# An eight-core transformer block in float32: the order of the last 4 MB of modulation weights, and the layout of the first small loads

## The diff under test

The conditioning vectors and the per-feature columns, which were two loads that write few bytes in each of 128 partitions, become one load of 16 rows of 3,584 bytes; TensorE transposes it into PSUM, and ScalarE reads it there. `ada_rows` loses its last four chunks. Their 4 MB come as `ada_gate` (three chunks of 1 MB) and `ada_gate_end` (two of 0.5 MB), issued by SyncE after slot 60 of the gathers has landed, and TensorE multiplies them with the broadcast silu of the condition, straight into rows, with bias and gain rows from a small load of two rows (`late_rows`). All 64 slots are gathered whole; the short tensors of indices and the matmuls that only keep TensorE occupied (`WARM`) are gone. The sum over slots is held in one bank of 512 columns. The output is stored in columns 0 to 447 and 448 to 511 of each partition.

```diff
--- before.py
+++ after.py
@@ -58,6 +58,8 @@
     COL_AT[_k] = _n
     _n += _w
 NCOLS = _n
+SMALL_N = 16
+SMALL_W = 1 + -(-NCOLS // SMALL_N)
 
 
 TABLES = {"rot_cos": LT * ROPE // 2, "rot_sin": LT * ROPE, "rot_q": 3 * ROPE // 2}
@@ -80,8 +82,7 @@
 
 
 _ORDER = ("ada_mix*6 ada_rows ada_mix*2 ada_rows*2 w_lora ada_rows w_gate*2 uq*2 w_gate uk w_gate ada_rows w_gate*2 ada_rows "
-          "w_gate*2 ada_rows w_poolx*4 uv w_pool ada_rows w_out*2 ada_rows w_out*2 ada_rows*3 wq*8 "
-          "ada_rows*4")
+          "w_gate*2 ada_rows w_poolx*4 uv w_pool ada_rows w_out*2 ada_rows w_out*2 ada_rows*3 wq*8")
 
 
 def _stream():
@@ -101,9 +102,12 @@
 
 X_BEFORE = [1, 2, 4, 5]
 ROUTE_BEFORE = [0, 4, 16, 32]
-AT_ONCE = SLOTS - 6
-LAST = 2
-WARM = {s: 4 for s in range(SLOTS - 9, SLOTS - 4)} | {SLOTS - 4: 3, SLOTS - 3: 3}
+BEHIND = SLOTS - 4
+GATES = 3
+ENDS = 2
+GATE_W = 2 * P
+END_W = GATE_W // ENDS
+FRONT = D // 2 - END_W // 2
 
 
 def _use_count(at):
@@ -161,16 +165,14 @@
...
-        cond = sb("cond", [P, KC, 2])
         silu = sb("silu", [P, KC, QUARTER])
...
-        modf_raw = sb("modf_raw", [P, 4 * KC])
-        modf = sb("modf", [P, 4 * KC])
+        modf_raw = sb("modf_raw", [P, 3 * KC])
+        modf = sb("modf", [P, 3 * KC])
         gcol_mix = sb("gcol_mix", [P, KC])
-        gcol_ffn = sb("gcol_ffn", [P, KC])
...
@@ -182,12 +184,13 @@
...
-        o_ss = sb("o_ss", [P, 2])
+        o_ss = sb("o_ss", [P, 1])
...
+        small = Region(sb.at)("small", [SMALL_N, SMALL_W * P])
         hf_tok = sb("hf_tok", [P, D])
...
@@ -292,12 +295,13 @@
...
         x_mid_tok = y_tok
-        idx_last = [[sb(f"idx_last{s}_{n}", [P, 1], U32) for n in range(2)] for s in range(LAST)]
-        idx_side = [sb(f"idx_side{n}", [P, 1], U32) for n in range(2)]
-        gcol_row = sb("gcol_row", [P, D // 2])
-        gcol_diag = Region(START)("gcol_diag", [P, KC, P])
+        gain_row = sb("gain_row", [P, D // 2])
         assert sb.at <= LATE_END
 
+        sb = Region(START)
+        late_rows = sb("late_rows", [P, P + D])
+        silu_gate = sb("silu_gate", [P, KC, OWN])
+        assert sb.at <= START_END
         sb = Region(RING_AT)
         RING = (arena_bytes - RING_AT) // (4 * CHUNK)
         ring = [sb(f"ring{b}", [P, CHUNK]) for b in range(RING)]
@@ -335,8 +339,8 @@
 
         rows_loaded, rows_spread, rows_copied = map(sem, ("rows_loaded", "rows_spread", "rows_copied"))
         silu_cleared, ident_ready, fold_ready = map(sem, ("silu_cleared", "ident_ready", "fold_ready"))
-        cond_in, cols_in, table_in, keys_in, kv_w_in = map(
-            sem, ("cond_in", "cols_in", "table_in", "keys_in", "kv_w_in"))
+        small_in, table_in, keys_in, kv_w_in = map(sem, ("small_in", "table_in", "keys_in", "kv_w_in"))
+        small_turned, cols_ready = sem("small_turned"), sem("cols_ready")
...
@@ -375,15 +379,13 @@
...
-        gcol_ready, gdiag_ready, final_rows_done, final_rows_ready = map(
-            sem, ("gcol_ready", "gdiag_ready", "final_rows_done", "final_rows_ready"))
+        late_in, silu_gate_ready = sem("late_in"), sem("silu_gate_ready")
+        final_rows_done, final_rows_ready = sem("final_rows_done"), sem("final_rows_ready")
+        gate_in = [sem(f"gate_in{n}") for n in range(GATES + ENDS)]
+        gate_rows_done = sem("gate_rows_done")
...
-        idx_last_ready, idx_side_ready = sem("idx_last_ready"), sem("idx_side_ready")
-        v_last_in = [sem(f"v_last_in{n}") for n in range(LAST - 1)]
-        v_side_in = [sem(f"v_side_in{n}") for n in range(2)]
...
-        acc_left = sem("acc_left")
         o_sq_ready, o_sum_done, o_std_ready, out_ready, out_stored = map(
             sem, ("o_sq_ready", "o_sum_done", "o_std_ready", "out_ready", "out_stored"))
 
@@ -421,8 +423,15 @@
                 wait_free(sp, at)
                 w = a[name].shape[2]
                 sp.dma_start(ring[at % RING][:, 0:w], a[name][i]).then_inc(ring_in[at % RING], 16)
-            for n in range(2):
-                w = slice(n * D // 4, (n + 1) * D // 4)
+            sp.wait_ge(rows_in[BEHIND % RING], 16 * (BEHIND // RING + 1))
+            for n in range(GATES):
+                wait_free(sp, NCH + SLOTS + n)
+                sp.dma_start(ring[(NCH + SLOTS + n) % RING][:, :], a["ada_gate"][n]).then_inc(gate_in[n], 16)
+            wait_free(sp, NCH + SLOTS + GATES)
+            for n in range(ENDS):
+                w = slice(n * KC * END_W, (n + 1) * KC * END_W)
+                sp.dma_start(ring[(NCH + SLOTS + GATES) % RING][:, w], a["ada_gate_end"][n]).then_inc(gate_in[GATES + n], 16)
+            for n, w in ((0, slice(0, FRONT)), (1, slice(FRONT, D // 2))):
                 sp.wait_ge(out_ready, n + 1)
                 sp.dma_start(out[:, w], x_mid_tok[:, w]).then_inc(out_stored, 16)
             sp.wait_ge(out_stored, 32)
@@ -472,52 +481,28 @@
                 at = NCH + s
                 if s == SLOTS // 2:
 
-                    pool.wait_ge(gcol_ready, 1)
-                    g.tensor_tensor(gcol_diag[:, :, :], ident[:, :].unsqueeze(1).to_broadcast([P, KC, P]),
-                                    gcol_ffn[:, :].unsqueeze(2).to_broadcast([P, KC, P]), ALU.mult).then_inc(gdiag_ready, 1)
+                    g.tensor_copy(silu_gate[:, :, :], silu[:, :, 0:1].to_broadcast([P, KC, OWN])).then_inc(silu_gate_ready, 1)
                 if s % 8 == 0:
                     pool.wait_ge(idx_ready, s // 8 + 1)
                 wait_free(pool, at)
-                if s >= SLOTS - LAST:
-                    continue
                 g.indirect_dma_start(out=ring[at % RING][:, :], out_offset=None, in_=a["experts"],
                                      in_offset=bass.IndirectOffsetOnAxis(ap=idx[:, s:s + 1], axis=0),
                                      ).then_inc(rows_in[s % RING], 16)
-
-            halves = a["experts"].rearrange("e (t d) -> (e t) d", t=2)
-            pool.wait_ge(idx_last_ready, 2 * LAST)
-            for l in range(LAST):
-                s = SLOTS - LAST + l
-                g.indirect_dma_start(out=ring[(NCH + s) % RING][:, 0:D], out_offset=None, in_=halves,
-                                     in_offset=bass.IndirectOffsetOnAxis(ap=idx_last[l][0][:, :], axis=0),
-                                     ).then_inc(rows_in[s % RING], 16)
-            for l in range(LAST - 1):
-                s = SLOTS - LAST + l
-                g.indirect_dma_start(out=ring[(NCH + s) % RING][:, D:2 * D], out_offset=None, in_=halves,
-                                     in_offset=bass.IndirectOffsetOnAxis(ap=idx_last[l][1][:, :], axis=0),
-                                     ).then_inc(v_last_in[l], 16)
-            quarters = a["experts"].rearrange("e (t d) -> (e t) d", t=4)
-            pool.wait_ge(idx_side_ready, 2)
-            for side in range(2):
-                at = D + side * D // 2
-                g.indirect_dma_start(out=ring[(NCH + SLOTS - 1) % RING][:, at:at + D // 2], out_offset=None, in_=quarters,
-                                     in_offset=bass.IndirectOffsetOnAxis(ap=idx_side[side][:, :], axis=0),
-                                     ).then_inc(v_side_in[side], 16)
 
         @block.scalar
         def _(act):
             step = Steps(act, act_step)
             f = nc.scalar.activation
 
-            act.dma_start(cond[:, :, :], a["cond"]).then_inc(cond_in, 16)
+            act.dma_start(small[:, :], a["small"]).then_inc(small_in, 16)
             act.dma_start(same_rows[0:2, :], a["rows"]).then_inc(rows_loaded, 16)
-            act.dma_start(cols[:, :], a["cols"]).then_inc(cols_in, 16)
 
             act.wait_ge(ones_ready, 1)
             f(spare[:, 0:1], ones[:, 0:1], ACT.Silu)
-            act.wait_ge(cond_in, 16)
+            act.wait_ge(small_turned, 1)
             act.wait_ge(silu_cleared, 1)
-            f(silu[:, :, 0:2], cond[:, :, :], ACT.Silu).then_inc(silu_ready, 1)
+            f(silu[:, :, 0:2], bank(6, SMALL_N).rearrange("p (k s) -> p k s", s=2), ACT.Silu).then_inc(silu_ready, 1)
+            f(cols[:, :], ps[:, 6, SMALL_N:SMALL_N + NCOLS], ACT.Copy).then_inc(cols_ready, 1)
 
             f(spare[:, 1:2], ones[:, 0:1], ACT.Sqrt)
 
@@ -543,7 +528,7 @@
             act.wait_ge(rows_spread, 1)
             f(same[:, :], bank(7, NSAME), ACT.Copy).then_inc(rows_copied, 1)
             f(scale_row[:, :], bank(4), ACT.Copy).then_inc(rows_copied, 1)
-            act.wait_ge(cols_in, 16)
+            act.wait_ge(cols_ready, 1)
             for k in range(KC):
                 mod_copy(k)
                 if k == 2:
@@ -640,6 +625,7 @@
             route_copies(1)
             route_copies(2)
             route_copies(3)
+            act.dma_start(late_rows[0:2, :], a["late_rows"]).then_inc(late_in, 16)
             for s in range(SLOTS):
                 if s in ROUTE_BEFORE:
                     gate_e(ROUTE_BEFORE.index(s))
@@ -648,14 +634,11 @@
                 if s == SLOTS - 8:
                     act.wait_ge(final_rows_done, 1)
```

(122 more changed lines are left out.)

## The computation

```python
mod = jax.nn.silu(c) @ w_ada[layer] + b_ada[layer]          # w_ada: 1024 x 6144
sh_m, sc_m, gt_m, sh_f, sc_f, gt_f = jnp.split(mod[:, None, :], 6, axis=-1)
...
x_mid = x + gt_m * rmsnorm(y, g_mix_post[layer])
hf = modulate(rmsnorm(x_mid, g_ffn_pre[layer]), sh_f, sc_f)
x_new = x_mid + gt_f * rmsnorm(
    peer_ffn(hf, peer_wq[layer], peer_keys[layer], peer_u[layer], peer_v[layer]),
    g_ffn_post[layer])

# peer_ffn, for each token
q = (xc @ peer_wq).reshape(n_tok, PEER_HEADS, 2, PEER_HALF)
s = jnp.einsum('thpc,pnc->thpn', q, peer_keys)
# the best 16 of each half, then the best 16 of their 256 sums: experts, g = softmax(best)
u = peer_u[experts]
v = peer_v[experts]
a = jax.nn.gelu(jnp.einsum('thkd,td->thk', u, xc), approximate=False) * g
return jnp.einsum('thk,thkd->td', a, v)
```

## Where the time went without the edit

| what | before |
|---|---|
| time, median of 3 runs | 390.73 us (390.65 to 391.17) |
| time of the profiled execution | 390.97 us |
| its span, slowest core | 389.2 us (cores 386.6 to 389.2) |
| granted TensorE clock, by core | 0.753 to 0.770 of full |
| bytes moved by DMA, slowest core | 127.13 MB, mean 327 GB/s |
| queue 0 (gathers) / queue 1 (SyncE's loads) | 67.11 MB / 59.25 MB |
| queue 10 (ScalarE's loads: cond, rows, cols, tab, keys) | 580 packets, 0.44 MB, 0.4% of 16 engines' span |
| busy: PE, DVE, ACT, POOL | 66%, 57%, 18%, 26% |
| mean busy share of the DMA engines, in tenths, 40 slices | 6999999999999999999999999999999999999991 |
| chain that ended last, share by engine | DMA 44%, PE 26%, DVE 16%, issue 6% |

### One profiled run, no edit

One profiled execution on the slowest core, in us unless ns is written; L12 is line 12 of the kernel. 1 busy time (PEld: TensorE's weight loads), 2 busy tenths in 40 slices (PEclk: granted clock), 3 DMA queues, 4 the chain that ended last, 5 costly groups with the idle time before them and its releaser, 6 DMA issues.

```text
span 389.2 us, 5093 instructions; the slowest of 8 cores (386.6 to 389.2 us)
## 1 busy us (share of the span) xinstructions
PE 255.2 (66%) x2001; PEld 167.2 (43%) x2001; DVE 220.6 (57%) x549; ACT 71.2 (18%) x180; POOL 102.5 (26%) x90
## 2 busy tenths in 40 slices
PE   1997989488899760796246562836626566556993
PEld 0674778355568750686123220412203222222862
DVE  0335358835631648187699459844499444444454
ACT  2432133022311020021412003100021000000103
POOL 0000003950010000026431641373423544333200
PEclk9999889789999895698765855675556655555898
DMA  6999999999999999999999999999999999999991
GB/s 200 311 348 336 344 341 336 349 317 338 345 334 343 340 346 349 322 318 346 342 346 344 344 343 335 338 317 344 341 345 333 335 345 344 342 309 345 340 324 48
DMA packets 18908, 127.13 MB, mean 327 GB/s; under 512 B 2370, under 2 KB 2882, under 8 KB 4548
## 3 DMA queue, kind: packets, MB, share of 16 engines
q0 software_dynamic: 9520, 67.11, 50.3%
q1 hardware_dynamic: 8784, 59.25, 45.0%
q10 hardware_dynamic: 580, 0.44, 0.4%
HBM read 126.53 MB, written 0.26 MB: 326 GB/s over the span
## 4 chain that ended last, share of the span: by engine, by line
DMA 44%; PE 26%; DVE 16%; issue 6%; SPq 3%; ACT 2%; POOL 2%; DVEq 0%
DMA ring<-in_experts,idx 30%; DMA ring<-in_ada_mix 9%; PE ps L1091 8%; DMA ring<-in_experts,idx_last 6%; PE ps L1275 5%; PE ps L1039 2%; PE ps L993 2%; SPq L423 2%; POOL ring L483 2%; PE ps L1169 1%; PE ps L1138 1%; DVE pick L880 1%; DVE pick L884 1%; PE ps L1098 1%; PE ps L1182 1%
## 5 line engine op out<-in xcount | busy, mean ns | idle before, releaser
L1275 PE MATMUL ps<-ring,diag 128*64 128x256 f32 x512 | 104.4, 560 | 81.9 <-DVE diag L941 81.6
L933 DVE SCALAR_TENSOR_TENSOR ring<-ring,hf_tok 128x1024 f32<-128x1024 f32 x64 | 78.4, 1226 | 67.7 <-DMA ring<-in_experts,idx 66.2
L483 POOL DMA_INDIRECT ring<-in_experts,idx x62 | 74.6, 1203 | 159.7 <-PE ps L1275 90.9
L1275 PEld LDWEIGHTS ps<-ring,diag 128*64 128x64 f32 x512 | 45.6, 193 | 137.2 <-DVE diag L941 113.4
L703 DVE SCALAR_TENSOR_TENSOR ring<-ring,silu_row 128x1024 f32<-128x1024 f32 x32 | 37.7, 1222 | 10.3 <-DMA ring<-in_ada_rows 10.3
L647 ACT ACTIVATE gel<-dot 128x1 f32<-128x1 f32 x64 | 13.0, 203 | 146.7 <-DVE ring L933 146.7
L1091 PE MATMUL ps<-ring,hfd 128*64 128x128 f32 x256 | 18.2, 307 | 8.0 <-issue 8.0
L1039 PE MATMUL ps<-w_kva,x_t 128*128 128x192 f32 x96 | 20.9, 377 | 1.5 <-DVE w_kva L722 1.5
L1091 PEld LDWEIGHTS ps<-ring,hfd 128*64 128x64 f32 x256 | 17.1, 159 | 8.9 <-issue 8.8
L941 DVE TENSOR_SCALAR diag<-fold,gel,gate 128x64 f32<-128x64 f32 x64 | 19.9, 311 | 0.9 <-ACT gel L647 0.8
L1039 PEld LDWEIGHTS ps<-w_kva,x_t 128*128 128x128 f32 x96 | 18.7, 222 | 3.8 <-issue 2.2
(11 more groups left out here) (220 smaller groups left out, 326.7 us busy)
## 6 DMA issues: line engine op xcount, KB each, us to landing
ring<-in_ada_rows SPq DMA_DIRECT2D x16, 1024.0 KB, 23.6
ring<-in_ada_mix SPq DMA_DIRECT2D x8, 1024.0 KB, 19.3
ring<-in_w_gate SPq DMA_DIRECT2D x8, 1024.0 KB, 27.7
ring<-in_wq SPq DMA_DIRECT2D x8, 1024.0 KB, 24.6
ring<-in_w_poolx SPq DMA_DIRECT2D x4, 1024.0 KB, 22.2
ring<-in_w_out SPq DMA_DIRECT2D x4, 1024.0 KB, 17.0
x_t<-in_x_t SPq DMA_DIRECT2D x4, 768.0 KB, 18.9
ring<-in_uq SPq DMA_DIRECT2D x2, 768.0 KB, 31.5
```

Source lines behind the costliest of these rows:

```text
L483: g.indirect_dma_start(out=ring[at % RING][:, :], out_offset=None, in_=a["experts"], in_offset=bass.IndirectOffsetOnAxis(ap=idx[:, s:s + 1 ...
L933: v.scalar_tensor_tensor(out=u, in0=u, scalar=1.0, in1=hf_tok[:, :], op0=ALU.mult, op1=ALU.mult, accum_out=dot[:, s:s + 1]).then_inc(dot_r ...
L1275: ins = mm(ps[half * OWN:(half + 1) * OWN, 2 + side, 0:D // 4], diag[s % 4][:, :], rows[:, at:at + D // 4], start=(s == 0), stop=(s == SLO ...
```

## Expected

The DMA engines were taken to bound the kernel, at about 340 GB/s. 390.7 + 4.5 (gap) - 2.0 (tail) - 0.4 (drain) - 0.4 (head) = 392.4 us, range 387.8 to 396.0.

## Measured

Run time went up by 2.7%.

| what | before | after |
|---|---|---|
| time, median (10 runs each) | 391.05 us (390.27 to 392.48) | 402.29 us (400.43 to 407.36) |
| ratio of the times | | 1.027 (95% interval 1.0247 to 1.0292), about 10.6 us |
| spans of the 8 cores | 386.6 to 389.2 us | 396.7 to 401.9 us |
| time of the profiled execution | 390.97 us | 403.66 us |
| DMA bytes, mean rate of the slowest core | 127.13 MB, 327 GB/s | 127.11 MB, 316 GB/s |

The change made the kernel 2.7% slower. The forecast was 392.4 us, in a range of 387.8 to 396.0, so the direction held and the size did not. Some executions run with one die at a lower clock throughout and are some per cent longer: the medians and ranges here are over all executions, while the ratios, and the microseconds worked out from them, leave those out.

What follows compares the result with a forecast made beforehand.

Steps and rivals of the forecast that it cites:

- a smoother drain: At the end of the loads: whole rows drain more smoothly, 0.4 us won.
- The step that failed is the one on the tail: Behind the last landing: only half a gate chunk, two short VectorE operations and a store must pass; 2.0 us won.
- last piece lands at 380.4: Tail of the kernel before: the last piece lands at 380.4 us and the span ends 8.8 us later, at 389.2.
- The step on the gap: Ahead of the first gather: nothing queued from 170.8 to about 174.5 us, 4.5 us lost and not given back.
- The head step: In ScalarE's queue at the start: fewer small packets give back 0.4 us at most.

## Afterwards

### Why the prediction was right in direction and wrong in size

The forecast was 392.4 us: 4.5 us lost to idle DMA engines ahead of the first expert gather, 2.0 us won at the tail, 0.4 won by a smoother drain and 0.4 won at the head. Measured were 402.29 us, 1.027 times the kernel before, about 10.6 us more where 1.7 had been forecast.

**The main causes: idle DMA engines ahead of the first gather, 6.0 us, and a longer end, the other 4.6 us.** (The 4.6 us are what is left of the 10.6.) The kernel is bound by its 127 MB of loads: from 240 to 370 us the DMA engines are at 0.99 in both kernels. The four gate chunks used to be in the queues while TensorE, ScalarE and VectorE made the scores and the top-k; sent last, they leave nothing to move between the last `wq` chunk and the first gather. The trace shows 7.6 us of idle DMA time on core 0 and 11.5 us on the slowest core. With those 4 MB simply dropped from the kernel before, and VectorE's dot products with them, the time fell by 6.3 us and not by the 12.3 us that they take at 340 GB/s, so the gap cost 6.0 us (3.8 to 8.1). The gap is never given back, because the engines are full from there to the end.

**The step that failed is the one on the tail; it had the wrong sign.** It took 2.0 us off, and 0.4 more for whole rows; the end took about 4.6 us more. It had slot 63 land some 5 us ahead of the end, and only half a gate chunk to pass behind the last landing. In the trace the dot of slot 63 starts 15.7 us ahead of the end on the slowest core and 16.0 on core 0. Two costs were missing from it.

The first is the order of the last weights, 4.1 us. The forecast saw that slot 63 would come late beside the gate chunks, but not that the weight of slot 62 waits behind the dot of slot 63. On the slowest core of the changed kernel slot 62 had its dot and gelu by 382.2 us and its diagonal was made at 387.3. TensorE idled from 384.2 until 387.7, although the quickest gate chunk, issued at 372 to 373 us, had landed 11.5 us behind its issue: the chunk's products stand behind slot 62 in TensorE's order. Then 10.2 us of work came in one piece, at first at a granted clock of 0.50. The kernel before made both diagonals together as well, but on its slowest core its last two dots were 1.3 us apart, and here they are 5.4 us apart. With the last six weights made right behind their dots the kernel took 397.53 us, 1.0164 times the kernel before, and 6.0 us of TensorE's work followed the last diagonal: 4.1 of the 10.6 us (2.8 to 5.4) belong to this order. The Trainium skill, "TensorE: Matmul & The Clock Gate", section "Part 3: Packing small matmuls — row/col tiling", says that matmuls start and end in program order; here the gate's matmuls indeed stood behind slot 62's on all eight cores of the changed kernel.

The second is what is left when both the gap and this order are taken away. With the gate chunks ahead of the gathers, their buffers freed early, and the last weights made at once, the DMA engines were at 0.99 or more through the gathers, and the kernel still took 3.7 us (2.3 to 5.1) more than before. Its loads ended when those of the kernel before did, but the last dot started 2.2 us later in the mean of the cores, and the end followed it 1.8 us later. The changed kernel gathers the last two slots whole, where the kernel before brought the u halves first and the v rows in pieces. This fits the later dot: on core 0 of the kernel before, the dot of slot 63 started at 380.39, while the last pieces of its v row, issued at 360.1 and 361.4 us, landed 21.6 to 22.2 us later, at 382 to 383. (So the forecast's "last piece lands at 380.4" was the u half of slot 63, and the last pieces landed some 2 us later.) That whole gathers are this cost was not isolated by a run; for them the forecast had a gain of 0.4 us.

**The step on the gap had the mechanism right and its size low.** It said 4.5 us, mostly from the landing of the last `wq` chunk to the first rows. By the time of the kernel without the 4 MB it was 6.0, and 4.5 lies within that interval; by the traces it was 6 to 8 us of idle time on the six cores with the usual clock. A landing is the end of the slowest of 16 DMA engines. In the changed kernel, on core 0, that chunk was issued at 138.9 us and landed 30.1 us later, at 169.0, but the engines' share was already 0.30 from 166 to 168 us and 0.04 from 168 to 170. The gap starts when most engines have run out, some 3 us ahead of the landing. The Trainium skill, "DMA: Bandwidth & Descriptors", section "Why a DMA increments its semaphore by 16 and not by 1", says that the engines of one transfer finish independently and that only the full count of 16 stands for all the data. The shares and the landing in this trace agree with that. The gap's far end came where the forecast had it on six cores, whose first gathers were issued at 171.5 to 172.6 us. On the slowest core it was 176.5, where the granted clock was 0.50 to 0.54 from 160 to 166 us and 0.81 after, and core 0 had 0.76 rising to 1.00; that part belongs to this execution's slower pair of cores.

**The warming matmuls were not what the tail lacked.** The forecast counted a TensorE without them against the tail. With the weights at once, ratios of 1.0148 (1.0089 to 1.0208) with warming and 1.0164 (1.014 to 1.0189) without are the same within their intervals; the gate products raised the granted clock from 0.50 to 1.00 by themselves once they could start.

**The head step was harmless.** It gave 0.4 us at most; with the new head alone the ratio was 0.9988 (0.9953 to 1.0022). The 0.4 us for a smoother drain was not measured by itself.

**The sum.** Taken one after the other the runs give 3.7 us for all that remains with the chunks ahead of the gathers and the last weights at once, then 2.7 us (1.0 to 4.4) for sending the chunks last (from 1.0094 to 1.0164; the warming matmuls go with this step, and made no difference that could be measured), then 4.1 us for the deferred weights: 10.5 of the 10.6 us. The 2.7 us are the gap less what the end gains by having the gate chunks there; with 6.0 us for the gap, that gain is some 3.3 us, an estimate from the two. So gate chunks that come last do take something off the end, as the forecast held. Its net for this move, 4.5 - 2.0 = 2.5 us, is close to the 2.7 measured, by luck: both terms were low by about the same amount.

**The range was too narrow at its upper end,** at 396.0 us. It allowed 3.6 us above the forecast, and the two costs at the end that had no term came to 7.8 us together.

### What to carry to other kernels

In a kernel bound by loads, a load that looks as if it could wait may be the only thing in the queues while the next addresses are computed; before moving it, ask what is queued from the last load ahead of such a point to the first load behind it, and count the gap from the time when most engines run out, on the slowest core. A load put back as a filler helps only if its buffer comes free early: with buffers held until a later top-k the hole moved from 166 to 210 us, and the kernel was 1.7 us slower than with the chunks left last. At the end of a loop, make each item's last small step as soon as it can be made: two diagonals made together cost nothing that could be seen while their dots were 1.3 us apart, and 4.1 us once they were 5.4 us apart. And when a last item is brought in pieces, ask what its first piece lets start before you bring it whole.

### What the runs showed of the hardware that was not expected

- Gathers that started on empty queues ran below the usual rate: on core 0 of the changed kernel the share was 1.00 from 178 to 192 us and the rate 295 GB/s, against 344 GB/s in the same stretch of the kernel before and 339 GB/s from 240 to 370 us. The seven cores that were at a share of 0.98 or more there all showed it (293 to 325 GB/s, against 337 to 348 on the eight cores of before). By an estimate from these rates it costs core 0 another 14 x (1 - 295/344) = 2.0 us beside its 7.6 us of idle time. Why was not tested.
- The last `wq` chunk took 30.9 us from issue to landing with four more chunks queued behind it (before, core 0) and 30.1 us with none (after, core 0). In this one pair what was queued behind the transfer hardly counted.
- With three slots and four gate chunks in flight together, the dots of slots 61, 62 and 63 began 5.2 and 5.4 us apart on the slowest core, where those before them had come 2.9 to 3.5 us apart.
